# Norm, input projection and rotation in one stage per layer; kept cache rows copied during the feed-forwards; sample sparse attention with rows gathered by chunk

**Profile.** One profiled execution on the slowest core, in us unless ns is written; L12 is line 12 of the kernel. 1 busy time (PEld: TensorE's weight loads), 2 busy tenths in 40 slices (PEclk: granted clock), 3 DMA queues, 4 the chain that ended last, 5 costly groups with the idle time before them and its releaser, 6 DMA issues. The chain is left out here.

```text
span 4701.4 us, 61482 instructions
## 1 busy us (share of the span) xinstructions
PE 3680.1 (78%) x23400; PEld 3257.2 (69%) x23400; DVE 1594.0 (34%) x2971; ACT 899.3 (19%) x2152; POOL 1465.8 (31%) x1049
## 2 busy tenths in 40 slices
PE   2999644545289999995962779999956489999998
PEld 2999644544179999995852755665523289999997
DVE  4000353343533232233014435565622323232323
ACT  2000032011421010012001234454422211010002
POOL 2333231000053333335313013444420154333333
PEclk6999876566589999997985868999976689999999
DMA  3222257111311111111786131000013211111111
GB/s 117 94 91 76 102 155 259 55 41 54 122 44 43 48 41 50 41 45 67 274 284 197 64 69 24 18 15 14 1 47 104 80 41 44 43 45 46 41 48 57
DMA packets 335912, 364.51 MB, mean 78 GB/s; under 512 B 90145, under 2 KB 308450, under 8 KB 331190
## 3 DMA queue, kind: packets, MB, share of 16 engines
q1 hardware_dynamic: 301974, 225.90, 15.8%
q10 hardware_dynamic: 21616, 74.02, 4.8%
q0 software_dynamic: 12080, 61.28, 3.7%
HBM read 298.60 MB, written 116.87 MB: 88 GB/s over the span
## 5 line engine op out<-in xcount | busy, mean ns | idle before, releaser
L562 PE MATMUL ffn_ps<-ffn_x_hi,ffn_w_hi 128*128 128x384 f32 (+1 forms) x2112 | 687.7, 326 | 17.3 <-DVE ffn_x_lo L235 17.3
L562 PE MATMUL ffn_ps<-ffn_x_lo,ffn_w_hi 128*128 128x384 f32 (+1 forms) x2112 | 683.8, 324 | 0.0
L562 PE MATMUL ffn_ps<-ffn_x_hi,ffn_w_lo 128*128 128x384 f32 (+1 forms) x2112 | 682.8, 323 | 0.0
L407 POOL TENSOR_TENSOR ffn_w_hi<-ffn_w,ffn_zero 128x1024 fp32r<-128x1024 f32 (+2 forms) x152 | 253.9, 1671 | 918.2 <-PE ffn_ps L562 910.3
L2369 POOL TENSOR_TENSOR nsa_p_p<-nsa_p_p,nsa_p_w 128x63 f32<-128x63 f32 (+8 forms) x384 | 299.9, 809 | 510.5 <-DVE nsa_p_w L2325 499.1
L562 PEld LDWEIGHTS ffn_ps<-ffn_x_hi,ffn_w_hi 128*128 128x128 f32 x2112 | 398.4, 189 | 19.9 <-issue 18.8
L562 PEld LDWEIGHTS ffn_ps<-ffn_x_lo,ffn_w_hi 128*128 128x128 f32 x2112 | 398.6, 189 | 0.0
L562 PEld LDWEIGHTS ffn_ps<-ffn_x_hi,ffn_w_lo 128*128 128x128 f32 x2112 | 398.4, 189 | 0.0
L562 PE MATMUL ffn_ps<-ffn_h_hi,ffn_w_hi 128*128 128x384 f32 (+1 forms) x1056 | 347.2, 329 | 16.8 <-DVEq L630 16.8
L562 PE MATMUL ffn_ps<-ffn_h_hi,ffn_w_lo 128*128 128x384 f32 (+1 forms) x1056 | 345.9, 328 | 0.0
L562 PE MATMUL ffn_ps<-ffn_h_lo,ffn_w_hi 128*128 128x384 f32 (+1 forms) x1056 | 345.9, 328 | 0.0
(11 more groups left out here) (512 smaller groups left out, 6741.3 us busy)
## 6 DMA issues: line engine op xcount, KB each, us to landing
out<-in_cache_a_kv ACTq DMA_DIRECT2D x8, 4088.0 KB
ffn_w<-in_w_ffn_gate SPq DMA_DIRECT2D x44, 512.0 KB, 3.9
ffn_w<-in_w_ffn_up SPq DMA_DIRECT2D x44, 512.0 KB, 3.9
z_ab<-ab_in_o SPq DMA_DIRECT2D x90, 218.0 KB, 2.0
ab_in_w<-in_w_in_ab POOLq DMA_DIRECT2D x10, 1744.0 KB, 8.3
dil_s_kv<-in_cache_a_kv SPq DMA_DIRECT2D x16, 1024.0 KB, 36.6
nsa_s_kv<-in_cache_c_sel_kv SPq DMA_DIRECT2D x128, 128.0 KB, 2.0
dil_s_qb<-qk_ab POOLq DMA_DIRECT2D x24, 512.0 KB, 4.9
```

The lines of the kernel that those rows point to most:

```text
L407: g.tensor_tensor(hi, raw, zero.to_broadcast([P, kc * P]), ALU.subtract)
L562: last = nc.tensor.matmul(bank(q)[:, 0:n], x[:, slot, k], y[:, k, c:c + n], start=(k == 0 and m == 0), stop=(k == kc - 1 and m == 2))
```

**Timings so far.**

| what | us |
|---|---|
| median of three runs | 4717.05 |
| the profiled execution: time / span | 4703.0 / 4701.4 |
| TensorE busy, matmuls | 3680.1 (78%) |
| first layer: norm and first weight split | 58 to 110 |
| first layer: projection / rotation | 110 to 549 / 549 to 625 |
| first feed-forward | 1370 to 2180 |
| second layer: norm and first weight split | 2181 to 2234 |
| second layer: projection / rotation | 2234 to 2450 / 2450 to 2517 |
| sample sparse attention | 3468 to 3726 |
| second feed-forward | 3860 to 4665 |

**Reference program.**

```python
for layer in range(DEPTH):
    hn_p = rms_norm(hp, norm_g[layer, 0])
    hn_s = rms_norm(hs, norm_g[layer, 0])
    # layer 0: z = hn @ w_in_ab (1024 x 4360); q and k of the dilated attention: rope
    # layer 1: z = hn @ w_in_c  (1024 x 1840); q, k_sel, k_win: rope
    ...
    hp = hp + swiglu(rms_norm(hp, norm_g[layer, 1]), w_ffn_gate[layer], w_ffn_up[layer], w_ffn_down[layer])

def rope(x, pos):
    ...
    return jnp.concatenate([x1 * cos - x2 * sin, x2 * cos + x1 * sin], axis=-1)

# sample caches: the old rows move up by the DEC_SEQ = 4 new ones
ext = jnp.concatenate([buf, new], axis=1)
bufs.append(ext[:, T:])

# sparse attention of the sample rows: compressed, selected and window branch
p_cmp = masked_softmax(ein('bqhgd,bnhd->bqhgn', q, kc) * scale, mc)
imp = slc_importance(jnp.sum(p_cmp, axis=3), n_slc)
val, idx = lax.top_k(imp, min(N_SEL, n_slc))
ks, vs = gather_sel(idx)            # rows of a paged pool, by page_table
o_sel = ein('bqhgk,bqhkd->bqhgd', masked_softmax(ein('bqhgd,bqhkd->bqhgk', q_rot, ks) * scale, ms), vs)
o = gates[..., 0:1] * o_cmp + gates[..., 1:2] * o_sel + gates[..., 2:3] * o_win
```

**Patch.** One stage per layer now norms, projects and rotates. GpSimd loads and splits the first weight chunk ahead of its part of the norm, TensorE begins a tile of rows as soon as its group of 384 rows is split, ScalarE copies out the columns that are stored unrotated, and VectorE rotates from PSUM. The last tile holds 32 rows where it held 128. The copies of kept rows, cut in 40 pieces, are issued by ScalarE during the two feed-forwards, one ahead of each of the first 20 of their 22 hidden chunks. In the sample sparse attention GpSimd gathers 128 chunks of 16 rows per sequence with one indirect transfer, the compressed branch of all four pairs is done once at the start, keys are turned two steps at a time, and the scores of a pair are issued ahead of the previous pair's softmax product.

```diff
+def mix_in_stream(nc, tag, res, ssq, gain, ident, ones, w, chunks, tables, put, put_done, puts):
...
+    BANKS, SHIFT, SLOTS = 8, 4, 2
+    RO, RR = 5, 3
...
+            @block.gpsimd
+            def _(pool):
+                def load(c):
+                    at, n, _, _ = chunks[c]
+                    pool.dma_start(wt[:, :, 0:n], w_v[:, :, at:at + n]).then_inc(w_loaded, 16)
+
+                def split(c):
+                    j, n = c % SLOTS, chunks[c][1]
+                    pool.wait_ge(w_loaded, 16 * (c + 1))
+                    if c >= SLOTS:
+                        pool.wait_ge(summed, TILES * (c - SLOTS + 1))
+                    nc.gpsimd.tensor_tensor(w_hi[:, j, :, 0:n], wt[:, :, 0:n], zero[:].unsqueeze(1).to_broadcast([P, KD, n]), ALU.subtract)
+                    nc.gpsimd.drain()
+                    nc.gpsimd.tensor_tensor(w_lo[:, j, :, 0:n], wt[:, :, 0:n], w_hi[:, j, :, 0:n].bitcast(F32), ALU.subtract)
+                    nc.gpsimd.drain().then_inc(w_split, 1)
+
+                load(0)
+                nc.gpsimd.memset(zero[:], 0.0)
+                nc.gpsimd.drain()
+                split(0)
+                load(1)
+                norm.on_pool(pool)
+                for c in range(1, len(chunks)):
+                    split(c)
+                    if c + 1 < len(chunks):
+                        load(c + 1)
 
             @block.tensor
             def _(pe):
                 norm.on_pe(pe)
+                for q, (c, t) in enumerate(tiles):
+                    j, n, m = c % SLOTS, chunks[c][1], count(t)
+                    if t == 0:
+                        pe.wait_ge(w_split, c + 1)
+                    if c == 0 and t % 3 == 0:
+                        norm.wait_x(pe, t // 3)
+                    if q >= BANKS:
+                        if plain[q - BANKS]:
+                            pe.wait_ge(copied, n_plain[q - BANKS])
+                        if turned[q - BANKS]:
+                            pe.wait_ge(rotated, n_turned[q - BANKS])
+                    for k in range(KD):
+                        for a, (x, y) in enumerate(((x_hi, w_hi), (x_hi, w_lo), (x_lo, w_hi))):
+                            last = nc.tensor.matmul(ps[0:m, bank_of(q), 0:n], x[:, k, t * P:t * P + m], y[:, j, k, 0:n],
+                                                    start=(k == 0 and a == 0), stop=(k == KD - 1 and a == 2))
+                    last.then_inc(summed, 1)
...
+                for q, (c, t) in enumerate(tiles):
+                    if plain[q]:
+                        e, n, m = n_plain[q] - 1, chunks[c][1], count(t)
+                        act.wait_ge(summed, q + 1)
+                        if e >= RO:
+                            act.wait_ge(o_stored[e % RO], 16 * (e // RO))
+                        nc.scalar.activation(o[0:m, e % RO, 0:n], ps[0:m, bank_of(q), 0:n], ACT.Copy).then_inc(copied, 1)
...
+                        h0 = 0
+                        for at, h, _ in chunks[c][3]:
+                            x = ps[0:m, bank_of(q), at:at + h * DA].rearrange("p (h d) -> p h d", d=DA)
+                            spread = lambda a: tab[0:m, t, a].unsqueeze(1).to_broadcast([m, h, DA])
+                            v.tensor_tensor(r[0:m, j, h0:h0 + h], x, spread(0), ALU.mult)
+                            v.tensor_tensor(u[0:m, h0:h0 + h], x, spread(1), ALU.mult)
+                            h0 += h
+                        v.drain()
+                        for a in range(2):
+                            to, other = (slice(b * HALF, (b + 1) * HALF) for b in (a, 1 - a))
+                            last = v.tensor_tensor(r[0:m, j, 0:h0, to], r[0:m, j, 0:h0, to], u[0:m, 0:h0, other], ALU.add)
+                        v.drain().then_inc(rotated, 1)
...
+                    if plain[q]:
+                        e = n_plain[q] - 1
+                        sp.wait_ge(copied, e + 1)
+                        sp.dma_start(to[row, at:at + n], o[0:m, e % RO, 0:n]).then_inc(o_stored[e % RO], 16)
+                    if turned[q]:
+                        e, h0 = n_turned[q] - 1, 0
+                        sp.wait_ge(rotated, e + 1)
+                        for _, h, dst in turns:
+                            sp.dma_start(dst[row], r[0:m, e % RR, h0:h0 + h].rearrange("p h d -> p (h d)")).then_inc(r_stored[e % RR], 16)
+                            h0 += h
...
-def project(nc, tag, xT, lo, kc, w, out, n, put_done, puts, meanwhile=None):
...
                 for i, (f0, nf) in enumerate(PARTS):
                     for f in range(nf):
+                        for dst, src in kept_rows[f0 + f:f0 + f + 1]:
+                            act.dma_start(dst, src).then_inc(kept, 16)
...
-def rope(nc, tag, z, segs, cos, sin, out):
...
-                with sp.Fori(0, PAIRS // 2) as i:
-                    for j in range(2):
-                        u = 2 * i + j
-                        sp.wait_ge(pair_done, u + 1)
-                        for b in range(2):
-                            sp.dma_start(kv[:, j, NP:STEPS, b], win[bass.ds(2 * u + b, 1)].rearrange("o (a p) c -> p (o a) c", p=P)).then_inc(loaded[j], 16)
-                            with sp.Fori(0, NP) as a:
-                                page = sp.value_load(pages[0:1, bass.ds((2 * u + b) * NP + a, 1)], min_val=0, max_val=sel_pool.shape[0] - 1)
-                                sp.dma_start(kv[:, j, bass.ds(a, 1), b].rearrange("p a c -> p (a c)"),
-                                             sel_pool[bass.ds(page, 1)].rearrange("o p c -> p (o c)")).then_inc(loaded[j], 16)
...
+            @block.gpsimd
+            def _(pool):
+                for u in range(PAIRS):
+                    if u >= 2:
+                        pool.wait_ge(p_used, TURNS * (u - 1))
+                    for b in range(2):
+                        nc.gpsimd.indirect_dma_start(out=kv[:, u % 2, b], out_offset=None, in_=sel_chunks,
+                                                     in_offset=bass.IndirectOffsetOnAxis(ap=idx[:, 2 * u + b:2 * u + b + 1], axis=0)).then_inc(kv_loaded[u % 2], 16)
...
+                all_scores(0)
+                for u in range(1, PAIRS):
+                    all_scores(u)
+                    mix(u - 1)
+                mix(PAIRS - 1)
...
-        N_C, TURN = 460, 2
-        SEQS = DEC_B * N_C * TURN // IN_C
-        assert SEQS * IN_C == DEC_B * N_C * TURN
-
-        def keep_rows(eng, i):
-            for n in range(SEQS):
-                b = bass.ds(i * SEQS + n, 1)
-                for to, of, w in keep:
-                    eng.dma_start(to[b, 0:w - DEC_T], of[b, DEC_T:w]).then_inc(kept, 16)
+        kept_rows = []
+        for b in range(DEC_B):
+            for to, of, w in keep:
+                parts = 2 if w == PAST else 1
+                edge = [DEC_T + (w - DEC_T) * n // parts for n in range(parts + 1)]
+                kept_rows += [(to[b, x - DEC_T:y - DEC_T], of[b, x:y]) for x, y in zip(edge, edge[1:])]
+        half = len(kept_rows) // 2
+        assert half <= KF
...
+        chunks_ab = [(at, 384, None, [(0, 384 // DA, qk_ab[:, at:at + 384])]) for at in range(0, 2 * QA, 384)]
+        chunks_ab += [(at, min(404, IN_AB - at), z_ab, []) for at in range(2 * QA, IN_AB, 404)]
+        chunks_c = [(at, n, z_c, [(0, n // DA, qk_c[:, at:at + n])]) for at, n in ((0, 384), (384, 320), (704, 320))]
+        chunks_c += [(at, 408, z_c, [(to - at, KVH, qk_c[:, out:out + KVW])]) for at, to, out in ((CQ, OFF_SEL, CQ), (CQ + 408, OFF_WIN, CQ + KVW))]
...
-            mixer_in("ab", res[:], ssq[:], k["gain00"], i["w_in_ab"][0], z_ab, 436, 1)
-        rope(nc, "rope_a", z_ab, ((0, 2 * GA * HA),), c["cos"], c["sin"], qk_ab)
+            mix_in_stream(nc, "ab_in", res[:], ssq[:], k["gain00"], k["ident"], k["ones"], i["w_in_ab"][0], chunks_ab, c["turns"], stream_rows, put, 1)
...
-            mixer_in("c", res[:], ssq[:], k["gain10"], i["w_in_c"][0], z_c, N_C, 2, keep_rows)
-        rope(nc, "rope_c", z_c, ((0, HC), (OFF_SEL, KVH), (OFF_WIN, KVH)), c["cos"], c["sin"], qk_c)
+            mix_in_stream(nc, "c_in", res[:], ssq[:], k["gain10"], k["ident"], k["ones"], i["w_in_c"][0], chunks_c, c["turns"], stream_rows, put, 2)
```

More of the change, by code:

```diff
@@ L244, in on_pool @@
                                              ALU.subtract).then_inc(self.lo_pool, 1)
-def norm_stream(nc, tag, res, ssq, gain, ident, ones, hi, lo, put, put_done):
+def mix_in_stream(nc, tag, res, ssq, gain, ident, ones, w, chunks, tables, put, put_done, puts):
+    BANKS, SHIFT, SLOTS = 8, 4, 2
+    RO, RR = 5, 3
+    NMAX = max(n for _, n, _, _ in chunks)
+    HMAX = max(sum(h for _, h, _ in turns) for _, _, _, turns in chunks)
+    HALF = DA // 2
+    w_v = w.rearrange("(k p) n -> p k n", p=P)
+    count = lambda t: P if t < PT else NS
+    tiles = [(c, t) for c in range(len(chunks)) for t in range(TILES)]
+    plain = [chunks[c][2] is not None for c, _ in tiles]
+    turned = [bool(chunks[c][3]) for c, _ in tiles]
+    n_plain = [sum(plain[:q + 1]) for q in range(len(tiles))]
```

(259 more changed lines are left out.)

322 lines of the change are left out of this document (115 added, 207 removed).

**Effect.** The edit saved 6.2% of the run time.

The changed kernel takes 4423.12 us (median of four runs, 4415.69 to 4426.04), for 4715.51 us before on the same chip: a ratio of 0.9385, 95% interval 0.9356 to 0.9414.

| stage | before, us | after, us | difference |
|---|---|---|---|
| first layer: norm, projection, rotation | 566.8 | 471.3 | -95.5 |
| first feed-forward | 807.9 | 808.0 | +0.1 |
| second layer: norm, projection, rotation | 335.4 | 225.6 | -109.8 |
| new rows, compression | 193.3 | 196.3 | +3.0 |
| prompt sparse attention | 758.9 | 771.7 | +12.8 |

A forecast was written before the change was run, and what follows sets the result against it. TensorE was taken to bound the first projection, store waits to slow the second, and SyncE's page issue to bound the sample attention. Savings of 100 + 120 + 95 - 5 = 310 us gave 4407 us, range 4360 to 4460.

The forecast's parts named there:

- a forecast of 100: First layer: 25 us from an earlier first matmul plus the 76 us rotation stage go, about 100 us; projection keeps 435 us.
- Rotation hides behind the matmuls: Both input layers: rotation on VectorE hides behind the matmuls, saving 76 us in the first layer and 65 us in the second.
- The second projection's waits for stores go: Second layer's projection: the 31 us in which TensorE waits, as copies wait for stores queued with kept-row copies, go.
- The feed-forwards take the copies for nearly nothing: Both feed-forwards: they take the 48 MB of kept rows, at most 2 MB per hidden chunk, for 5 us more in all.
- The way to a slower kernel that the forecast named: Feed-forwards: each of sixteen 2 MB pieces holds back weights, TensorE losing 36 us each, 576 us more; slower had chance 0.02.
- The first matmul comes 25 us sooner in each layer: Start of both input layers: weight load ahead of the norm; first layer's matmuls from about 84 us, not 109.6; 25 us each.
- The sample attention falls to 160 us: Sample attention: with gathers in place of 128 page loads, 258 us become about 160, so 95 us go.
- The start: Sample attention: an estimated 25 us to start, one term of the about 160 us.
- The first two scores and the first product: Sample attention: part of the four scores and four products, put at 12 us each.
- The two waits for gathers: Sample attention: third and fourth pairs' gathers wait for buffers freed by an earlier pair's product, two waits of 15 us.

**Why the prediction was right in its sum, and which steps missed.**

The forecast was 4407 us, in a range of 4360 to 4460; 4423.12 us were measured, 292 us below the 4715.51 before, for a forecast of 310. The main cause is that three stretches in which TensorE stood idle are gone: the rotation stages (put back alone, they cost 139 us), the end of the second projection, where stores waited beside the kept-row copies (copies put back alone: 73 us), and the one-by-one page loads of the sample attention (put back alone: 137 us, of which some 50, by an estimate, are pages that landed late in that run). Nothing was given back in the feed-forwards.

That the sum came so near is in part luck. The profiled executions differ by 277 us, 33 short of the forecast; the medians are kinder, as the profiled execution before was a short one. And the first layer came down by 95.5 us for a forecast of 100, although its start gave 11 us less than forecast, because its matmuls took 431.0 us for 436.3, which the forecast had left as it was.

**Rotation hides behind the matmuls: right.** The forecast counted 76 and 65 us for it. With the rotation put back as a stage of its own the kernel took 4555.59 us, a ratio to the kernel before of 0.9690 for 0.9385, or about 140 us, and the two input stages grew by 74 and 62 us. The first projection's matmuls take 430 us with and without the rotation beside them.

**The second projection's waits for stores go: right in cause and size, misplaced in part.** The forecast was 31 us, the idle part of a 216 us stretch in which TensorE worked 185, all put down to waits of TensorE; it now works 183.3 of 185 us. In the kernel before, TensorE waited only 3.9 us for earlier results to be copied out. Its last product was done at 2424.7 us, and the remaining 25 us went by while the copies of the last tiles waited for stores to free their slots:

```profile
2352.26 0.75 PE L342 MATMUL c_in_ps<-c_in_w_hi,c_x_hi 128*128 128x460 f32 x1 [3.92 <-ACT c_in_o L360]
...
2446.15 0.56 ACT L360 ACTIVATE c_in_o<-c_in_ps 128x460 f32<-128x460 f32 x1 [34.40 <-DMA z_c<-c_in_o]
```

With the copies put back into that stage the kernel took 4488.95 us, and the stage grew by 67 us, because stores that land in 2.0 us by the median took up to 63.2. So the move is worth more to the joined stage than it was to the old one.

**The feed-forwards take the copies for nearly nothing: right.** The forecast was 5 us for both. The first lasted 807.9 us before and 808.0 after, the second 823.0 and 818.7, and GpSimd waits in each for its first weight alone; the slowest weight load landed in 7.8 us, for 5.3 before, with the median at 3.8 in both. The way to a slower kernel that the forecast named, weights held back by each 2 MB piece, did not come up.

**The first matmul comes 25 us sooner in each layer: the step that failed.** Counted from the start of the stage it came 14.1 us sooner in the first layer (37.5 us for 51.6) and 13.0 in the second (38.9 for 51.9). The forecast named 84 us as the new start and had no term for what the load would meet. The load took 8 us in the kernel before, where the store was issued 29 us ahead of it. Issued at the start of the stage it meets the 4.2 MB store of the residual, and lands after 18 us. With that store held back until the weights were there, the first matmul came at 85.3 us in place of 95.9, each input stage was 9.7 us shorter, and the kernel took 4402.55 us, a ratio of 0.9347 for 0.9385; the intervals of these ratios overlap. The Trainium skill, "DMA: Bandwidth & Descriptors", section "Issuing engines are not separate DMA queues", says that transfers of the scalar, sync and gpsimd engines run on the same 16 DMA engines and interleave, whoever started them. The trace agrees: GpSimd's load went from 18 to 8 us when SyncE's store was moved.

**The sample attention falls to 160 us: mis-sized.** It fell from 257.4 to 177.1 us, 80 us for a forecast of 95. The forecast's 258 less 160 is 98, of which it counted 95. Its cause stands: with the pages loaded one by one in the new order of work the stage took 313.7 us and the kernel 4552.95, though some 50 us of that are pages landing late, by an estimate. Two terms were too small. The start: 34 us pass before the first keys are turned, for an estimate of 25, as TensorE waits 21.5 us for query rows that were issued beside four gathers of 2.1 MB; with the pages loaded one by one, after those rows, it waited 5.9. The first two scores and the first product: they took 45 us for 36, of which TensorE waited 6.5 for ScalarE, busy with the first pair's softmax; the granted clock was 0.88 there. The two waits for gathers were as forecast, 16.6 and 16.7 us for 15. Not all of the gain is the gathers': TensorE was busy for 136 us in the old stage, 99 in the new one and 102 with the new order and single page loads. So the new order (compressed branch of all pairs at once, keys turned two steps at a time, scores ahead of the previous product) saves TensorE some 35 us of work, which shortens the stage only when the keys come in time.

**Not forecast: the prompt's sparse attention.** It has the same 4240 matmuls as before, and took 771.7 us for 758.9, at a granted clock of 0.89 for 0.91; the difference is largest in the second 160 us of the stage, 0.82 for 0.89. In the four altered kernels it took 768 to 772 us, so none of the parts put back alone brings the old time again. The profiled execution before was also 12.5 us below its median of 4715.51, so this may be scatter between executions; why the clock is lower there stays open. Nor was it tried how much the new order of the sample attention is worth beside the old one when both gather.

**What to carry to other kernels.**

Look for the stretches in which the bounding engine does nothing at all, and ask whether another engine can do that work inside a stretch that it bounds: a pass through DRAM that costs 76 us alone cost nothing behind matmuls that left VectorE free. Put bulk copies where the DMA share is low and the loads run ahead of their use, not where short rings of stores set the pace. When a load is moved earlier, list what else is issued in the same microsecond, and order the transfers by who is waited for first: here that was worth about 10 us per layer.

**What was not expected of the hardware.**

- Two transfers issued 0.2 us apart by different engines, a 4.2 MB store and a 1.6 MB load, slowed the load from 8 to 18 us; holding the store back cost nothing that shows.
- Copies of 48 MB of kept rows, spread over two feed-forwards, moved the first by 0.1 us and the second by -4.3, while the same copies in an input stage of 226 us cost it 67 us.
- One indirect transfer of 128 rows of 16 KB keeps GpSimd for 0.94 us, while 16 page loads, each with a page number read first, keep SyncE for 24 us in the kernel before.
